# Ten products of constants on TensorE in the last two RWKV chunks of a hybrid decoder block

## The chip, the cores and the metric

The kernel runs on the 8 cores of one Trainium2 chip. Every core runs the same list of instructions over eight chunks of 128 tokens and puts out 128 rows; no core waits for another. The metric is the device time of the slowest core, in microseconds (us). A core has TensorE (PE, matrix products; PEld is its weight load), VectorE (DVE), ScalarE (ACT), GpSimd (POOL) and the queue of SyncE (SP) that issues most DMAs. Four cores lie on each of the two dies.

## The reference

The input is one sequence of 1,024 tokens with 1,024 features. A projection feeds two head groups, gated linear attention (GLA) and RWKV-7; their outputs are projected back, then follow an attention to 256 memory tokens and a SwiGLU feed-forward layer. The part that matters here is the RWKV-7 group: 8 heads of 64, whose state S (64 by 64 for a head) goes through

```
S = S * w_t + (S a_t) b_t^T + v_t k_t^T        y_t = S_t r_t
```

for each token t. The memory tokens' keys and values, `mem_n @ wkv`, do not depend on the sequence and can be computed at any time before the attention.

## The kernel before, in words

The sequence is cut into 8 chunks of 128 tokens (`NC = 8`, `LAST = 7`). For a chunk the recurrence becomes products of 64 by 64 matrices: the grams of keys and decays, the inverse of a triangular matrix by three rounds of merging (`MERGES = (16, 32, 64)`, called levels 0, 1 and 2), the removal (L1255 to L1279) and the state (L1289, L1290). Each engine runs its own list of instructions, written out by hand, in the order in which the Python functions call them. TensorE's list is that of `rwkv_tensor`: `over_chunks` calls `core(c, prev, after, nxt)` for c from 0 to 7, with `prev = c - 1`, `after = c + 1` and `nxt = c + 2` where these exist. In one call TensorE does chunk c's merging, the removal and state of the chunk before, the grams of the chunk after, and the keys of the chunk after that:

- `keys.key_norms`, `keys.logits`, `keys.gates`, `keys.turn_v`, `keys.cumsum`, `keys.bonus`, `keys.turn_keys` are the products of the next keys (L1147, L1132/L1133, L1156, L1165, L1172, L1182, L1192). In the calls with c = 6 and c = 7 there are none, since `nxt` is None.
- `removal` (L1255, L1259, L1266) and `removed` (L1275, L1277, L1279) take 16 records each; a product of float32 operands runs in two passes, and each pass is a record. `removed` waits for DVE, which makes `rwkv_entry` (L1781).
- A level is L1360 for groups a and b, something to fill the wait, then L1394 (L1364, L1367 and L1398 at level 2). ACT and DVE turn and copy in between. The filling at all three levels is `memory.product` (L930), 12 products for the memory's keys or values; L1289 and L1290 stand at level 1.
- L1360 of level 0 waits for the chunk's diagonal blocks, which POOL solves and two DMAs carry (`gathered`).

After the call with c = 7 come `finish(LAST)`, which repeats removal and removed for chunk 7 and makes the outputs (L1297 to L1303), and `close(LAST)` with two products with `pair_ones` (L1315, L1318) and at its end four products of constants (L1321). Then the tail begins: output projection, memory attention and feed-forward layer. It has such products too, in an `idle` of its own (L2081). They multiply the identity by 512 columns of the constants that stay in SBUF (`k.idle = con[:, 0:HALF]`), write a PSUM bank that nobody reads at that point, and no instruction waits for them by a semaphore. What follows them on TensorE stands behind them.

Of the kernel before, what the change touches and what calls it, by code (L numbers as in the profile page):

```python
# [805 lines left out]
def at(steps, name, chunk):  # L806

    return before(steps, chunk) + steps_of(steps, chunk).index(name) + 1
# [286 lines left out]
def blocks(x, width):  # L1095
    if len(x.shape) == 2:
        return x.rearrange("p (n b) -> p n b", b=width)
    return x.rearrange("p h (n b) -> p h n b", b=width)
# [140 lines left out]
def rwkv_tensor(nc, pe, k, t, memory):  # L1239
    mm, bank, const = nc.tensor.matmul, t.bank, k.const  # L1240
# [6 lines left out]
    def removal(c):  # L1247
        pe.wait_ge(t.core_dve, at(CORE_DVE, f"left{LEVELS[-1]}_b", c))
        pe.wait_ge(t.core_act, at(CORE_ACT, "last", c))
        keys.act_prep(c, "keep_k")  # L1250
        pe.wait_ge(memory.by_dve, done_by(MEM_DVE, f"added{c - 1}_1" if c else f"gain{MC - 1}"))
        p, px = t.p[c % HELD], t.px[c % 2]
        for h in range(RH):
            s = slice(h * RN, (h + 1) * RN)
            mm(bank[rows(h), 5, (h // 2) * P:(h // 2) * P + RN], t.tok["a"][c % HELD][HALVES[0], s], p[HALVES[0], h, :],  # L1255
               start=True, stop=True)
        for h in range(RH):
            s = slice(h * RN, (h + 1) * RN)
            ins = mm(bank[rows(h), 5, (h // 2) * P + RN:(h // 2 + 1) * P], t.tok["a"][c % HELD][:, s], px[:, h, :],  # L1259
                     start=True, stop=True)  # L1260
        ins.then_inc(t.fin_pe, 1)
        if c:
            pe.wait_ge(t.fin_dve, at(FIN_DVE, "state_sum", c - 1))
        for h in range(RH):
            s = slice(h * RN, (h + 1) * RN)
            ins = mm(bank[:, 4, s], t.ak[c % HELD][:, h, :], t.tok["v"][c % HELD][:, s], start=True, stop=True)  # L1266
        ins.then_inc(t.fin_pe, 1)

    def removed(c):
        p, px = t.p[c % HELD], t.px[c % 2]  # L1270
        pe.wait_ge(t.fin_act, at(FIN_ACT, "keep_w", c))
        pe.wait_ge(t.fin_dve, at(FIN_DVE, "entered", c))
        outs = [bank[:, 4 + h % 2, (h // 2) * RN:(h // 2 + 1) * RN] for h in range(RH)]
        for h in range(RH):
            mm(outs[h][HALVES[0]], p[HALVES[0], h, :], t.hu[HALVES[0], h, :], start=h < 2, stop=False, skip_group_check=True)  # L1275
        for h in range(RH):
            mm(outs[h][HALVES[1]], px[:, h, :], t.hu[:, h, :], start=h < 2, stop=False, skip_group_check=True)  # L1277
        for h in range(RH):
            ins = mm(outs[h], t.wt[rows(h), h // 2, :], t.entry[rows(h), h // 2, :], start=False, stop=h >= RH - 2,  # L1279
                     skip_group_check=True)  # L1280
        ins.then_inc(t.fin_pe, 1)
# [11 lines left out]
    def outputs(c):  # L1293
        pe.wait_ge(t.fin_act, at(FIN_ACT, "keep_u", c))
        outs = [bank[rows(h), 1, (h // 2) * P:(h // 2 + 1) * P] for h in range(RH)]
        for h in range(RH):
            mm(outs[h], t.entry[rows(h), h // 2, :], t.ar[rows(h), h // 2, 1, :], start=h < 2, stop=False,  # L1297
               skip_group_check=True)
        for h in range(RH):
            mm(outs[h], t.tok["v"][c % HELD][:, h * RN:(h + 1) * RN], t.rk[h // 2][:, h % 2, :], start=False, stop=False,  # L1300
               skip_group_check=True)
        for h in range(RH):
            ins = mm(outs[h], t.hu[:, h, :], t.rb[h // 2][:, h % 2, :], start=False, stop=h >= RH - 2, skip_group_check=True)  # L1303
        ins.then_inc(t.fin_pe, 1)

    def finish(c):
        removal(c)
        removed(c)
        memory.product(pe, LAST, 0, 0)
        outputs(c)  # L1310
        memory.product(pe, LAST, 0, 1)
# [12 lines left out]
    def core(c, prev, after, nxt):  # L1324
        p = t.p[c % HELD]

        def act(name):
            pe.wait_ge(t.core_act, at(CORE_ACT, name, c))

        def dve(name):  # L1330
            pe.wait_ge(t.core_dve, at(CORE_DVE, name, c))

        if after is not None:
            keys.gram_n(after)
        if prev is not None:
            removal(prev)
        if after is not None:
            keys.grams(after)
        if nxt is not None:
            keys.key_norms(nxt)  # L1340
        if prev is not None:
            removed(prev)
        if nxt is not None:
            keys.logits(nxt)

        last = LEVELS[-1]
        last_gram = c if after is None else after
        pe.wait_ge(t.gram_dve, at(GRAM_DVE, "gram3", last_gram))
        pe.wait_ge(t.gathered, SPREAD * (c + 1))
        for lv, width in enumerate(MERGES):  # L1350
            for g in "ab":
                if lv < last:
                    pe.wait_ge(t.gram_pool, at(GRAM_POOL, f"merge{lv}_{g}", c))
                if lv:
                    dve(f"left{lv - 1}_{g}")
                b = JOIN_BANK[g]
                if lv < last:
                    for n, h in enumerate(HEADS[g]):
                        for half in HALVES:
                            ins = mm(blocks(bank[half, b, n * RN // 2:(n + 1) * RN // 2], width), t.merge[half, lv, h, :],  # L1360
                               every_other(p[half, h, :], width, 1), start=True, stop=True)
                else:
                    for n, h in enumerate(HEADS[g]):
                        mm(bank[HALVES[0], b, n * RN:(n + 1) * RN], t.nx[c % 2][HALVES[1], h, :], p[HALVES[1], h, :],  # L1364
                           start=True, stop=True)
                    for n, h in enumerate(HEADS[g]):
                        ins = mm(bank[HALVES[0], LEFT_BANK[g], HALF // 2 + n * RN:HALF // 2 + (n + 1) * RN], p[HALVES[0], h, :],  # L1367
                                 const["ident_64"][HALVES[0], :], start=True, stop=True)
                ins.then_inc(t.core_pe, 1)
            if lv == 0:  # L1370
                if prev is not None:
                    pe.wait_ge(t.fin_act, at(FIN_ACT, "keep_u", prev))
                if c:
                    memory.product(pe, c - 1, 0, 0)
            elif lv == 1:
                if nxt is not None:
                    keys.turn_v(nxt)
                if c:
                    memory.product(pe, c - 1, 0, 1)
                if prev is not None:  # L1380
                    state(prev)
            else:
                if c:
                    memory.product(pe, c - 1, 1, 0)
                else:
                    memory.norm_tensor(pe, 0)
            for m, g in enumerate("ab"):
                act(f"turn{lv}_{g}")
                if lv < last:
                    dve(f"pt{lv}_{g}")  # L1390
                for n, h in enumerate(HEADS[g]):
                    if lv < last:
                        for half in HALVES:
                            ins = mm(bank[half, LEFT_BANK[g], n * RN // 2:(n + 1) * RN // 2],  # L1394
                                     t.qp[half, m, P + n * RN:P + (n + 1) * RN], t.qp[half, m, n * RN // 2:(n + 1) * RN // 2],
                                     start=True, stop=True)
                    else:
                        ins = mm(bank[HALVES[0], LEFT_BANK[g], n * RN:(n + 1) * RN],  # L1398
                                 t.qp[HALVES[0], m, HALF // 2 + n * RN:HALF // 2 + (n + 1) * RN],
                                 t.qp[HALVES[0], m, n * RN:(n + 1) * RN], start=True, stop=True)  # L1400
                ins.then_inc(t.core_pe, 1)
            if nxt is not None:
                if lv == 0:
                    keys.gates(nxt)
                elif lv == 1:
                    keys.cumsum(nxt)
        if prev is not None:
            pe.wait_ge(t.fin_dve, at(FIN_DVE, "state_sum", prev))
        if c:
            memory.product(pe, c - 1, 1, 1)  # L1410
        else:
            memory.norm_tensor(pe, 1)
        if nxt is not None:
            keys.bonus(nxt)
            keys.turn_keys(nxt)
# [1065 lines left out]
```

## Time and profile before

| | us |
|---|---|
| median of 3 runs | 788.61 |
| lowest and highest run | 786.31 and 796.02 |
| profiled execution, its own time | 789.12 |
| its span (slowest core, core 2) | 787.4 |
| spans of the 8 cores | 763.6 to 787.4 |

The profiled execution's time is 0.5 us above the median of the runs. What follows in this document is worked out against 789.12 us, of which 1.7 us lie around the span. The granted TensorE clock is given as a share of full speed: 1.00 is 2.4 GHz and 0.50 is 1.2 GHz. Times of instructions are us from the start of the core's own span, so the same instruction has another time on another core.

### The profile page before, as it was taken

Reading aid. Unit: us, or ns where it says so; the run is one execution under the profiler, and the core shown is the slowest. Engines: PE = TensorE matmul, PEld = TensorE weight load, DVE = VectorE, ACT = ScalarE, POOL = GpSimd, SP = SyncE. Lnnn points to the kernel's source line nnn. Section 1 sums busy time; section 2 is a strip of 40 time slices with the busy share of each in tenths; the row PEclk is TensorE's granted clock in tenths of the full one; section 3 lists DMA queues with packets and bytes.
Section 4 is the critical chain, followed back from the end, with each engine's and each line's share of the span. In section 5 each row is a group of like instructions: output and inputs, shape, how many; then the busy total and the mean of one; then the engine's idle time right before and its main releaser. Section 6 shows DMA issues by size and latency. Waiting matters only on the chain. (4 is left out here: it accounts for less than half of the span.)

```text
span 787.4 us, 14177 instructions; the slowest of 8 cores (763.6 to 787.4 us)
## 1 busy us (share of the span) xinstructions
PE 701.9 (89%) x6016; PEld 590.3 (75%) x6016; DVE 406.6 (52%) x506; ACT 352.1 (45%) x500; POOL 201.1 (26%) x330
## 2 busy tenths in 40 slices
PE   2699999999999986989989898979995788899995
PEld 2588898877778774869778787878983566688884
DVE  1322220123376374665675676763215762689894
ACT  3715131123345344654645555523213562687773
POOL 2832322312114381605071633615000000000000
PEclk9697979999999997567999999999778898999998
DMA  6412111200102105000003003000312990689990
GB/s 198 177 68 84 54 55 53 76 32 27 54 27 74 41 7 218 9 8 12 5 11 117 8 9 117 9 8 12 111 55 56 337 381 27 214 268 333 357 378 27
DMA packets 34081, 81.00 MB, mean 103 GB/s; under 512 B 20433, under 2 KB 21474, under 8 KB 27234
## 3 DMA queue, kind: packets, MB, share of 16 engines
q1 hardware_dynamic: 34018, 80.09, 30.1%
q8 instruction: 48, 0.79, 0.4%
q14 instruction: 15, 0.12, 0.1%
HBM read 78.50 MB, written 1.57 MB: 102 GB/s over the span
## 5 line engine op out<-in xcount | busy, mean ns | idle before, releaser
L418 PE MATMUL banks<-proj_h_hi,proj_w_hi 128*128 128x512 f32 (+2 forms) x344 | 130.9, 380 | 2.8 <-DVE shared L704 2.8
L418 PE MATMUL banks<-proj_h_hi,proj_w_lo 128*128 128x512 f32 (+2 forms) x344 | 128.0, 372 | 0.0
L418 PE MATMUL banks<-proj_h_lo,proj_w_hi 128*128 128x512 f32 (+2 forms) x344 | 127.9, 372 | 0.0
L559 POOL TENSOR_TENSOR proj_w_lo<-proj_w,proj_w_hi 128x512 fp32r<-128x512 f32 x54 | 70.5, 1327 | 172.8 <-ACT proj_w_hi L442 172.6
L2268 DVE TENSOR_TENSOR tail_w_lo<-ring,tail_w_hi 128x2048 fp32r<-128x2048 f32 x45 | 102.4, 2289 | 23.2 <-ACT tail_w_hi L2185 23.1
L2185 ACT CAST tail_w_hi<-ring 128x2048 fp32r<-128x2048 f32 x45 | 85.6, 1911 | 28.2 <-PE tail_bank L2065 13.0
L442 ACT CAST proj_w_hi<-proj_w 128x512 fp32r<-128x512 f32 x54 | 30.8, 618 | 125.5 <-PE banks L418 125.5
L418 PEld LDWEIGHTS banks<-proj_h_hi,proj_w_hi 128*128 128x128 f32 x344 | 68.5, 199 | 15.2 <-DVE shared L704 3.2
L418 PEld LDWEIGHTS banks<-proj_h_hi,proj_w_lo 128*128 128x128 f32 x344 | 68.3, 199 | 10.8
L418 PEld LDWEIGHTS banks<-proj_h_lo,proj_w_hi 128*128 128x128 f32 x344 | 68.4, 199 | 10.2 <-issue 0.2
L1619 POOL TENSOR_TENSOR shared<-shared 64x14 f32<-64x14 f32 (+6 forms) x112 | 37.2, 332 | 149.3 <-DMA shared<-raw_blocks 141.2
L2062 PE MATMUL tail_bank<-tail_w_hi,tail_a_hi 128*128 128x512 f32 (+1 forms) x128 | 49.3, 390 | 9.7 <-ACT tail_w_hi L2185 7.5
L2062 PE MATMUL tail_bank<-tail_w_hi,tail_a_lo 128*128 128x512 f32 (+1 forms) x128 | 48.5, 384 | 0.0
L1622 POOL TENSOR_TENSOR shared<-shared 64x14 f32<-64x14 f32 (+6 forms) x112 | 40.4, 361 | 8.8
L725 DVE TENSOR_TENSOR shared<-banks,rstd 128x1024 f32<-128x1024 f32 x7 | 8.6, 1225 | 57.3 <-PE banks L418 57.3
L2062 PEld LDWEIGHTS tail_bank<-tail_w_hi,tail_a_hi 128*128 128x128 f32 x128 | 24.6, 192 | 17.0 <-issue 8.3
L1192 PE MATMUL banks<-consts,shared 128*128 128x128 f32 x96 | 17.9, 340 | 18.3 <-DVE shared L1730 15.9
L1637 POOL TENSOR_TENSOR shared<-shared,consts 128x256 f32<-128x256 f32 x32 | 33.3, 1069 | 0.0
L2065 PE MATMUL tail_bank<-tail_w_lo,tail_a_hi 128*128 128x512 f32 (+1 forms) x128 | 32.5, 379 | 0.0
L1192 PEld LDWEIGHTS banks<-consts,shared 128*128 128x128 f32 x96 | 13.1, 170 | 22.5 <-DVE shared L1730 18.1
L401 PE MATMUL banks<-consts,z_rwkv 128*128 128x128 f32 x64 | 12.5, 365 | 18.2 <-DMA z_rwkv<-in_x 15.3
L2062 PEld LDWEIGHTS tail_bank<-tail_w_hi,tail_a_lo 128*128 128x128 f32 x128 | 24.7, 193 | 4.4
(348 smaller groups left out, 1489.8 us busy)
## 6 DMA issues: line engine op xcount, KB each, us to landing
ring<-in_units SPq DMA_DIRECT2D x53, 1024.0 KB, 10.0
proj_w<-in_w_in SPq DMA_DIRECT2D x27, 512.0 KB, 3.3
z_rwkv<-in_x SPq DMA_DIRECT2D x8, 512.0 KB, 11.5
raw_blocks<-rwkv_gm SPq DMA_DIRECT2D x40, 8.0 KB, 1.6
rwkv_gm<-solved_blocks SPq DMA_DIRECT2D x40, 8.0 KB, 1.8
consts<-in_consts SPq DMA_DIRECT2D x1, 576.0 KB, 3.8
shared<-raw_blocks SPq DMA_DIRECT2D x8, 64.0 KB, 2.1
solved_blocks<-shared SPq DMA_DIRECT2D x8, 64.0 KB, 1.9
```

Source lines behind the costliest of these rows:

```text
L401: mm = nc.tensor.transpose(turn_b[:, c % 2, f, :], tok[:, c, f * P:(f + 1) * P], k.const["ident"])
L418: mm = nc.tensor.matmul(bank[:, u, h, 0:width], a[:, u, kt, :], b[:, kt, cols], start=(kt == 0 and m == 0), stop=(kt == KD - 1 and m == 2))
L442: nc.scalar.copy(w_hi[:, n % 2, ks], w[:, n % RAW, ks]).then_inc(w_rounded, 1)
L559: nc.gpsimd.tensor_tensor(w_lo[:, n % 2, ks], w[:, n % RAW, ks], w_hi[:, n % 2, ks].bitcast(F32), ALU.subtract).then_inc(w_split, 1)
L1192: ins = nc.tensor.transpose(bank[:, n, f * P:(f + 1) * P], x[:, f, :], k.const["ident"])
L1619: tt(product, y[:, above, j:j + 1].to_broadcast(shape), y[:, j:j + 1, after].to_broadcast(shape), ALU.mult).then_inc(t.solving, 1)
L1622: tt(y[:, above, after], y[:, above, after], product, ALU.add).then_inc(t.solving, 1)
L1637: nc.gpsimd.tensor_tensor(t.merge[:, lv, HS[g], :], t.nmat[:, HS[g], :], masks(k.const[f"merge{width}"], 4), ALU.mult).then_inc(t.gram_poo ...
L2062: mm(bank[:, b, 0:width], a[i * per + kt], whi[:, kt, :], start=(i + kt == 0 and a is hi), stop=False)
L2065: ins = mm(bank[:, b, 0:width], hi[i * per + kt], wlo[:, kt, :], start=False, stop=(i == units - 1 and kt == per - 1))
L2185: copy(w_hi[:, (n - first_unit) % SPLIT, :], raw[:, 0, :]).then_inc(w_rounded, 1)
L2268: tt(w_lo[:, u, :], ring.unit(dve, n, UNIT)[:, 0, :], w_hi[:, u, :].bitcast(F32), ALU.subtract).then_inc(w_split, 1)
```

## The change

Five products are added to each of the calls `core(6, ...)` and `core(7, ...)`, ten in all. A product takes the identity as its stationary operand and 512 columns of constants, and writes bank 6. Two stand between `removed(prev)` and L1360 of level 0, one between L1394 of level 0 and L1360 of level 1, one between L1360 of level 1 and the memory's products, one between L1394 of level 1 and L1364 of level 2. Nothing is removed, and nothing is added to another engine or queue.

```diff
+    def idle(n):
+
+        for _ in range(n):
+            mm(bank[:, 6, :], const["ident"], k.idle, start=True, stop=True)
+
     def finish(c):
...
             removed(prev)
         if nxt is not None:
             keys.logits(nxt)
+        else:
+            idle(2)
...
                 if nxt is not None:
                     keys.turn_v(nxt)
+                else:
+                    idle(1)
                 if c:
                     memory.product(pe, c - 1, 0, 1)
...
                 if nxt is not None:
                     keys.gates(nxt)
                 elif lv == 1:
                     keys.cumsum(nxt)
+            elif lv < last:
+                idle(1)
```

The order below is TensorE's, in the call with c = 7, from the end of `removed(6)` to the first products of the memory at level 0. Rows of one line number and form are put together. Before:

```order
L1266 MATMUL banks<-rwkv_tok_v,shared 128x64 x8
L1275 MATMUL banks<-rwkv_hu,shared 64x64 x8
L1277 MATMUL banks<-rwkv_hu,rwkv_px 64x64 x8
L1279 MATMUL banks<-rwkv_entry,rwkv_wt 128x64 x8
L1360 MATMUL banks<-rwkv_gm,shared 64x32 x16
L930 MATMUL banks<-mem_early_w_hi,mem_early_h_hi 128x256
```

and with the change (L1309 is the added product, L1367 is what was L1360):

```order
L1266 MATMUL banks<-rwkv_tok_v,shared 128x64 x8
L1275 MATMUL banks<-rwkv_hu,shared 64x64 x8
L1277 MATMUL banks<-rwkv_hu,rwkv_px 64x64 x8
L1279 MATMUL banks<-rwkv_entry,rwkv_wt 128x64 x8
L1309 MATMUL banks<-consts 128x512 x2
L1367 MATMUL banks<-rwkv_gm,shared 64x32 x16
L930 MATMUL banks<-mem_early_w_hi,mem_early_h_hi 128x256
```

The two products stand behind the removal and ahead of the first merge; nothing else moved. Further on in the same call, from the end of level 0 into level 1, the changed order has (L1403 is what was L1394):

```order
L1403 MATMUL banks<-rwkv_qp 64x32 x16
L1309 MATMUL banks<-consts 128x512
L1367 MATMUL banks<-rwkv_gm,shared 64x32 x16
L1309 MATMUL banks<-consts 128x512
L930 MATMUL banks<-mem_early_w_hi,mem_early_h_hi 128x256
```

Here one product stands on either side of the merge of level 1. Before, these rows were L1394, L1360 and L930 without them.

## Rows read from the trace of the kernel before

**Rows 1.** The page: busy time of TensorE, and its granted clock in 40 slices.

```profile
PE 701.9 (89%) x6016; PEld 590.3 (75%) x6016; DVE 406.6 (52%) x506; ACT 352.1 (45%) x500; POOL 201.1 (26%) x330
PEclk9697979999999997567999999999778898999998
```

**Rows 2.** Spans and clocks of the cores.

```profile
core 1: 786.9 us, clock 0.917
core 2: 787.4 us, clock 0.908
core 3: 763.6 us, clock 0.934
core 5: 785.5 us, clock 0.918
```

**Rows 3.** Windows of core 2: stretch, length, engines' busy times, granted clock, DMA.

```profile
519.00:545.60 26.60, 26.11 (x442) 23.77 (x438) 13.01 (x37) 7.16 (x17) 7.11 (x23) 0.98 0.05 8
545.60:550.70 5.10, 3.29 (x50) 3.03 (x49) 1.61 (x4) 1.63 (x2) 4.01 (x11) 1.00 0.07 15
550.70:560.90 10.20, 10.20 (x92) 9.69 (x92) 1.74 (x3) 1.11 (x3) 0.00 (x0) 0.50 0.61 212
560.90:578.00 17.10, 15.26 (x261) 13.98 (x260) 7.63 (x16) 5.68 (x12) 0.00 (x0) 1.00 0.09 26
578.00:588.30 10.30, 10.19 (x76) 9.55 (x76) 0.00 (x0) 0.96 (x2) 0.00 (x0) 0.50 0.16 64
```

**Rows 4.** Windows of core 1, at the same two places.

```profile
550.10:560.10 10.00, 10.00 (x91) 9.58 (x92) 1.75 (x3) 1.12 (x3) 0.00 (x0) 0.50 0.64 217
577.40:587.40 10.00, 9.99 (x74) 9.43 (x76) 0.00 (x0) 0.96 (x2) 0.00 (x0) 0.50 0.15 63
```

**Rows 5.** Windows of core 3, from L1275 of the call with c = 7.

```profile
541.20:564.30 23.10, 21.04 (x352) 19.49 (x352) 9.41 (x19) 6.80 (x15) 0.00 (x0) 1.00 0.33 115
564.30:573.60 9.30, 9.25 (x121) 8.60 (x122) 0.00 (x0) 1.55 (x3) 0.00 (x0) 1.00 0.16 66
```

**Rows 6.** Timeline of core 2, TensorE: start, length, line, records, idle before it.

```profile
526.88 0.94 PE L1230 MATMUL banks<-shared 64*128 64x128 f32 x12
527.75 1.14 PE L1275 MATMUL banks<-rwkv_hu,rwkv_gm 64*64 64x64 f32 x16
...
550.68 1.92 PE L1275 MATMUL banks<-rwkv_hu,shared 64*64 64x64 f32 x16 [1.21 <-DVE rwkv_entry L1781]
...
578.11 1.94 PE L1275 MATMUL banks<-rwkv_hu,rwkv_gm 64*64 64x64 f32 x16 [1.21 <-DVE rwkv_entry L1781]
...
591.85 1.02 PE L1315 MATMUL banks<-shared,consts 128*128 128x512 f32 x2
```

**Rows 7.** Timeline of core 3, TensorE, the same instructions.

```profile
518.19 1.14 PE L1275 MATMUL banks<-rwkv_hu,rwkv_gm 64*64 64x64 f32 x16
...
541.22 1.11 PE L1275 MATMUL banks<-rwkv_hu,shared 64*64 64x64 f32 x16 [1.20 <-DVE rwkv_entry L1781]
...
573.58 1.02 PE L1315 MATMUL banks<-shared,consts 128*128 128x512 f32 x2
```

**Rows 8.** Timeline of core 2 in the call with c = 5, around L1147.

```profile
487.79 0.49 PE L1230 MATMUL banks<-shared 64*128 64x128 f32 x4
488.21 1.12 PE L1147 MATMUL banks<-shared,consts 128*128 128x512 f32 x2
489.26 0.91 PE L1275 MATMUL banks<-rwkv_hu,rwkv_gm 64*64 64x64 f32 x12
```

**Rows 9.** Line L1321 of core 2: durations in ns, first and last start.

```profile
L1321 PE MATMUL banks<-consts x8: 590/592/592, 600.2 to 603.2; 128*128 128x512 f32 x8
```

**Rows 10.** Timeline of core 2, level 0 into level 1, call with c = 6.

```profile
533.60 1.12 PE L1394 MATMUL banks<-rwkv_qp 64*64 64x32 f32 x32
534.74 1.12 PE L1360 MATMUL banks<-shared 64*64 64x32 f32 x32
```

**Rows 11.** Timelines of core 6, then core 7: L1360 of level 0, call with c = 7.

```profile
542.55 1.71 PE L1360 MATMUL banks<-rwkv_gm,shared 64*64 64x32 f32 x32 [2.08 <-issue]
540.87 1.12 PE L1360 MATMUL banks<-rwkv_gm,shared 64*64 64x32 f32 x32 [1.11 <-issue]
```

## The prediction, made before the run

> **What bounds the kernel now.** I began with the page. TensorE is busy for 89% of the span, no other engine for more than 52%, and the slices of the clock show dips below full speed nearly throughout [rows 1]. So two things can cost time here: work on TensorE, and the speed at which it runs. The view of the cores comes next: the slowest are cores 1, 2 and 5 at 785.5 to 787.4 us, and core 3 runs the same instructions in 763.6 us at a clock of 0.934 against 0.908 [rows 2]. The metric is the slowest core, so I ask what happens on cores like 1 and 2, and use core 3 as the picture of an undisturbed one.
>
> The windows of core 2 divide the place of the change. In the call with c = 6 TensorE is busy for 26.11 of 26.60 us at 0.98. Then come 5.10 us with 3.29 us busy, still at 1.00. From L1275 on the clock is 0.50 for 10.20 us although TensorE is busy in all of them. It is 1.00 again for 17.10 us, and from the next L1275 on 0.50 for 10.30 us [rows 3]. Core 1 shows the same two falls [rows 4]. Core 3 shows neither: both stretches stand at 1.00 [rows 5]. In all these cases the same idle time stands ahead of L1275, 1.20 or 1.21 us until DVE has made `rwkv_entry` [rows 6, 7]. So a gap of 1.2 us is followed by a fall on some cores and by none on another; where in time it lies decides with it, and the change moves it.
>
> What the two falls cost is read between the same two instructions. From the L1275 of the call with c = 6 to L1315, core 2 takes 591.85 - 527.75 = 64.10 us [rows 6] and core 3 takes 573.58 - 518.19 = 55.39 us [rows 7]. The difference is 8.7 us: the price of two falls, about 4.3 us each.
>
> **What the change adds.** It removes nothing and moves no other instruction against its neighbours. No new wait arises on another engine, and no DMA. The cost is ten products on TensorE, whose price is as follows.
>
> - In a run of such products, eight records (four products, two passes each) start over 603.2 - 600.2 = 3.0 us, which is 0.429 us a pass and 0.86 us a product at full clock [rows 9].
> - A lone one among small products costs more. L1147 has the same form, 128x512 in float32. It starts at 488.21, and L1275 behind it at 489.26, so it takes 1.05 us; without it L1275 starts 0.07 us ahead of the modelled end of L1230, as L1147 itself does here [rows 6, 8]. Hence 1.05 us for the first product of each site.
> - A call has four sites, one of them with a second product: 4 x 1.05 + 0.86 = 5.06 us, and two calls 10.1 us.
>
> Next, what of it hides in waits. TensorE is nearly full in the call with c = 6 [rows 3]. Between L1394 of level 0 and L1360 of level 1 stand about 0.02 us after the modelled end [rows 10]. With the true wait hidden in that modelled end, perhaps 0.2 us at that site and as much ahead of L1364 could be covered; I take off 0.3 us in all. In the call with c = 7, L1360 of level 0 waits on some cores for the solved blocks, 2.08 us on core 6 and 1.11 us on core 7 [rows 11]. There the added products cover a wait. Core 2 has none, since it arrives late at half speed. The slow cores therefore pay **9.8 us** at full clock. Bounds for it: 4.3 us a call (five at 0.86) less the 0.3, which is 8.3 us, and, where a product falls into a stretch at 0.50, twice its price, up to 14 us if four of the ten do.
>
> The Trainium skill gives another price: by "TensorE: Matmul & The Clock Gate", Back-to-back issue gap, a product of 512 columns takes some 216 ns at the full clock. An estimate by that page is 20 passes x 0.216 = 4.3 us for the whole change. The rows disagree with it for float32, 429 ns a pass [rows 9], and the sum goes by the rows.
>
> **What it may give back.** The products end up ahead of L1275 in time, not in the gap before it: on the slow cores the first L1275 comes 4.9 us later against everything that precedes the call with c = 6, the second 9.8 us later. Cores 1 and 2 fall at the same L1275 in both places [rows 3, 4], so they have come to the same timing, and a shift of 4.9 us is large against the 0.2 us by which they can differ there. I therefore expect the first fall to go or to be much shorter. It may be shorter for a second reason: the two products at the first site come straight behind L1279, and on core 2 the clock came back while the large products L930 ran, after 10.20 us in which mostly small ones had run [rows 3, 6]. Large products that stand 1.9 us earlier may bring it back earlier. The second fall has no added product behind it, since `finish` has none; there only the timing helps, and I expect it to stay on most cores, by and large at its full price.
>
> So the sum for the slow cores: 9.8 added, 4.3 back for the first fall, and 0.5 back for the second (between 0 and 4.4, nearest to nothing, since core 2's two falls are alike). That is +5.0 us, from 789.1 to 794.1 us for the profiled kind of execution. It stands 0.5 us above the median of the runs, so the forecast for a median is **793.5 us**. Cores that are faster now, 6 and 7 for instance, gain the covered wait and stay behind the slowest by more than 5 us, if they fall no oftener than before. The tail takes what it is given: nothing in it starts by the clock on the wall, and I put no gain there.
>
> **The rivals.**
>
> 1. *The clock is not touched.* Both falls stay where they are, with the same length. Then the whole addition is paid: 789.1 + 9.8 = 798.9, about 798.5 us. For it: the falls follow the gap ahead of L1275 on cores 1 and 2, and the change leaves this gap alone. Against it: core 3 has the gap without a fall [rows 5, 7].
> 2. *Both falls go.* All cores run this stretch like core 3: 9.8 - 8.7 = +1.1 us, 790 us. For it: the two L1275 lie 27.43 us apart on core 2 and one such distance grows by 4.9 us, so that what helps the first could help the second.
> 3. *Faster than before.* Busy TensorE at four sites keeps the clock up in both calls and the core enters the close and the tail in the timing of core 3. Then the stretch gives +1.1 us as in rival 2, and the tail gives too: from L1315 to the end core 2 needs 787.4 - 591.85 = 195.5 us and core 3 763.6 - 573.58 = 190.0 us [rows 2, 6, 7]. The sum is 1.1 - 5.5 = -4.4 us, 784.5 us. It decides from the point where what the tail gives is more than 1.1 us. The Trainium skill speaks for this direction: "TensorE: Matmul & The Clock Gate", Part 1, says that the slow clock is the default and that sustained activity releases it. By that rule, the trace agrees only in part: core 2 was busy for 10.20 of 10.20 us and stood at 0.50 [rows 3].
> 4. *More falls.* The shifted timing makes the clock fall where it does not now (core 3 shows that a core can be free of them, and it may lose this), and added products run at half speed: +9.8, and 5 us more for those products, 804 us.
> 5. *No cost.* The products lie in waits that I do not see on the slow cores, 789 us. TensorE's 26.11 of 26.60 us speak against it [rows 3].
>
> **How the numbers follow.** Chances: the forecast 0.42, rival 1 0.20, rival 2 0.14, rival 3 0.08, rival 4 0.12, rival 5 0.04. The three runs before lie between 786.3 and 796.0 us, so each case carries some 3 us of its own to either side. The range of **785 to 801 us** takes in the forecast, rivals 1, 2 and 5 and about half of rival 3; it leaves out rival 4 and the tails. Two per cent, about what a measurement of this kernel can tell from no change, is 15.8 us: 772.8 to 804.4 us. Only rival 4 can pass the upper limit, with about half of its chance, and nothing that I have worked out reaches the lower one. That makes faster 0.02, within 0.91, slower 0.07. The likely sign within the two per cent is slower: the forecast and rivals 1 and 4 together hold 0.74.
>
> **What would show each step.** In the changed kernel's trace: ten products in twenty records of L1309, starts 0.43 to 0.53 us apart at full clock, and from L1279 to L1367 (what was L1360) of the call with c = 6 about 1.9 us more than before. If the clock was full, the L1275 of the call with c = 7 stands 23.1 + 4.9 = 28 us behind that of c = 6 (core 3's distance before was 23.03 us, [rows 7]). The windows from both L1275 on tell whether the clock falls: forecast, not or under 5 us at the first, about 10 us at the second. From the L1275 of c = 6 to L1315 the slowest core should need 64.1 + 5.0 = 69.1 us; rival 1 gives 73.9, rival 2 65.2, rival 4 more than 75. The waits of cores 6 and 7 ahead of L1360 should be gone.
>
> The prediction fails if the slowest core is decided elsewhere, by falls in the close or the tail that differ from run to run; if the price of a lone product is not that of L1147; or if the timing at which cores 1 and 2 arrive, which I take as shared and kept, is different in each execution.

## The result and the profile after

The changed kernel takes 792.75 us (median of 20 runs), the kernel before 788.24 us (median of 20). The ratio is 1.0059, with a 95% interval of 1.0042 to 1.0077: slower by 0.6%, within the two per cent. In some executions of every kernel here the cores of a die show a lower granted clock and the whole takes some per cent longer; the ratios, and the runs that are said to count below, leave these out. The forecast was 793.5 us. The sum behind it was made for one profiled execution, and there it did less well: the profiled execution of the changed kernel took 795.94 us, 6.8 us more than that of before, where +5.0 us were forecast, and the two falls of the clock did not behave as the sum had them.

The page of the changed kernel, its busy times and the clock in 40 slices, answers to [rows 1]:

```profile
span 794.2 us, 14217 instructions; the slowest of 8 cores (778.0 to 794.2 us)
PE 712.6 (90%) x6036; PEld 592.8 (75%) x6036; DVE 402.6 (51%) x506; ACT 352.0 (44%) x500; POOL 195.7 (25%) x330
PEclk9797979999999996669999769999889889999998
```

There are 20 records more, and 10.7 us more of busy time on TensorE. The spans by core answer to [rows 2]:

```profile
core 1: 786.7 us, clock 0.933
core 3: 790.7 us, clock 0.921
core 6: 794.2 us, clock 0.911
core 7: 778.0 us, clock 0.933
```

The slowest core is now core 6. Its windows from the L1275 of the call with c = 6 to L1320 (what was L1315) answer to [rows 3]; the columns are the same:

```profile
528.20:555.70 27.50, 25.73 (x364) 21.08 (x362) 9.89 (x25) 6.80 (x15) 11.16 (x33) 1.00 0.11 16
555.70:557.60 1.90, 1.86 (x30) 1.83 (x31) 1.71 (x3) 0.00 (x0) 0.00 (x0) 1.00 1.00 423
557.60:564.40 6.80, 6.80 (x41) 4.03 (x40) 0.00 (x0) 0.59 (x1) 0.00 (x0) 0.50 0.42 173
564.40:586.40 22.00, 20.21 (x300) 17.02 (x299) 7.63 (x16) 6.21 (x14) 0.00 (x0) 1.00 0.07 23
586.40:588.30 1.90, 1.88 (x30) 1.83 (x31) 0.00 (x0) 0.00 (x0) 0.00 (x0) 1.00 0.73 306
588.30:595.20 6.90, 6.90 (x50) 6.25 (x47) 0.00 (x0) 0.96 (x2) 0.00 (x0) 0.51 0.01 2
```

The clock still falls twice. It falls 1.9 us behind the start of L1275 and not at it, and it stays at 0.50 for 6.8 us, where it was 10.2 us before. Core 7 does not fall at either place:

```profile
518.00:545.40 27.40, 25.67 (x363) 21.02 (x362) 9.69 (x25) 6.80 (x15) 11.14 (x33) 1.00 0.13 23
545.40:573.00 27.60, 25.71 (x363) 21.12 (x363) 9.39 (x19) 6.80 (x15) 0.00 (x0) 1.00 0.22 83
573.00:582.20 9.20, 9.20 (x120) 8.52 (x121) 0.00 (x0) 1.55 (x3) 0.00 (x0) 1.00 0.16 66
```

The timeline of core 6, TensorE, shows the added products (L1309) at full and at half clock, and the same waits ahead of L1275 as in [rows 6]:

```profile
528.19 1.14 PE L1275 MATMUL banks<-rwkv_hu,rwkv_gm 64*64 64x64 f32 x16
...
531.37 1.99 PE L1309 MATMUL banks<-consts 128*128 128x512 f32 x4
533.29 1.12 PE L1367 MATMUL banks<-shared 64*64 64x32 f32 x32
...
555.74 1.11 PE L1275 MATMUL banks<-rwkv_hu,shared 64*64 64x64 f32 x16 [1.20 <-DVE rwkv_entry L1792]
...
558.01 1.97 PE L1279 MATMUL banks<-rwkv_entry,rwkv_wt 64*128 64x64 f32 x16
559.92 3.78 PE L1309 MATMUL banks<-consts 128*128 128x512 f32 x4
...
586.42 1.11 PE L1275 MATMUL banks<-rwkv_hu,rwkv_gm 64*64 64x64 f32 x16 [1.21 <-DVE rwkv_entry L1792]
...
598.70 0.59 PE L1320 MATMUL banks<-shared,consts 128*128 128x512 f32 x1
```

From the L1275 of c = 6 to L1320 core 6 takes 598.70 - 528.19 = 70.5 us. Core 2 took 64.1 us before [rows 6], so 6.4 us of the 6.8 us that the span has gained lie in this stretch. The slowest core of either execution reaches the stretch at almost the same time, core 2 at 527.8 us before and core 6 at 528.2 us now. That is chance: in the second execution core 6 stood at half clock for 23.9 us from 445.0 us on, in a part of the program that the change does not touch, and cores 1 and 2 reach the stretch at 518.9 and 519.1 us. By core, the stretch takes 64.3 us on cores 0 and 7 (no fall), 67.5 us on core 1 (one fall), and 70.4 to 70.5 us on the other five (two falls).

In what follows, "the first place" is the L1275 of the call with c = 7, "the second place" is the last L1275, and "the stretch" runs from the L1275 of c = 6 to the first product with `pair_ones` (L1315 before). A core falls at a place if its clock goes to 0.50 between 0.4 us ahead of the start of that L1275 and 5 us behind it.

### The profile page after: what moved, and what is told of

It reads as the page before. It is cut to its first block and busy times, and to the rows that moved or that the text cites. A ratio compares the mean times of both kernels' runs of the same rounds, so it can differ in the third digit from the quotient of the medians.

```text
span 794.2 us, 14217 instructions; the slowest of 8 cores (778.0 to 794.2 us)
## 1 busy us (share of the span) xinstructions
PE 712.6 (90%) x6036; PEld 592.8 (75%) x6036; DVE 402.6 (51%) x506; ACT 352.0 (44%) x500; POOL 195.7 (25%) x330
## 5 line engine op out<-in xcount | busy, mean ns | idle before, releaser
L559 POOL TENSOR_TENSOR proj_w_lo<-proj_w,proj_w_hi 128x512 fp32r<-128x512 f32 x54 | 70.5, 1328 | 172.8 <-ACT proj_w_hi L442 172.5
L418 PEld LDWEIGHTS banks<-proj_h_lo,proj_w_hi 128*128 128x128 f32 x344 | 68.5, 199 | 10.2 <-issue 0.2
L2073 PEld LDWEIGHTS tail_bank<-tail_w_hi,tail_a_hi 128*128 128x128 f32 x128 | 24.8, 194 | 17.1 <-issue 8.3
L1192 PE MATMUL banks<-consts,shared 128*128 128x128 f32 x96 | 15.7, 306 | 14.6 <-DVE shared L1741 12.1
L1648 POOL TENSOR_TENSOR shared<-shared,consts 128x256 f32<-128x256 f32 x32 | 27.7, 897 | 0.0
L2076 PEld LDWEIGHTS tail_bank<-tail_w_lo,tail_a_hi 128*128 128x128 f32 x128 | 23.5, 192 | 4.6
L741 DVE TENSOR_TENSOR proj_raw<-banks,rstd 128x1024 f32<-128x1024 f32 x9 | 11.0, 1225 | 30.9 <-PE banks L418 30.9
```

The costliest lines, as they stand in the source:

```text
L418: mm = nc.tensor.matmul(bank[:, u, h, 0:width], a[:, u, kt, :], b[:, kt, cols], start=(kt == 0 and m == 0), stop=(kt == KD - 1 and m == 2))
L559: nc.gpsimd.tensor_tensor(w_lo[:, n % 2, ks], w[:, n % RAW, ks], w_hi[:, n % 2, ks].bitcast(F32), ALU.subtract).then_inc(w_split, 1)
L1192: ins = nc.tensor.transpose(bank[:, n, f * P:(f + 1) * P], x[:, f, :], k.const["ident"])
L1648: nc.gpsimd.tensor_tensor(t.merge[:, lv, HS[g], :], t.nmat[:, HS[g], :], masks(k.const[f"merge{width}"], 4), ALU.mult).then_inc(t.gram_poo ...
L2073: mm(bank[:, b, 0:width], a[i * per + kt], whi[:, kt, :], start=(i + kt == 0 and a is hi), stop=False)
L2076: ins = mm(bank[:, b, 0:width], hi[i * per + kt], wlo[:, kt, :], start=False, stop=(i == units - 1 and kt == per - 1))
```

## The experiments

All compare with the kernel before on the same chip. Few of the executions in these sets count, of the kernel before no more than two in the first two sets, so the ratios are weak, and the weight lies on the stretch, which all eight cores show in each profile. Line numbers differ a little between these kernels; I name the instructions by their lines in the kernel before.

### Half of the change: the call with c = 6 alone

```diff
-        else:
+        elif c == 6:
             idle(2)
```

and the same condition at the other two places.

> The five products stand only in the call with c = 6; the call with c = 7 is as before. Theory T (timing): what changed the falls is that everything behind comes 4.6 us later (the distance of the two L1275 rose from 23.0 to 27.6 us). Then the fall behind the L1275 of c = 7 is already as in the changed kernel, begins some 2 us behind the start of L1275 instead of at it, and lasts under 10 us or is missing on some cores; the stretch from the L1275 of c = 6 to L1315 is 64 to 67 us on the slow cores. Rival N (neighbouring work): only the two products directly behind L1279 shorten the fall. Then this kernel has the falls of before, 10.2 us each, and pays 4.6 us: 68.7 us for the stretch. Slowest core against before: T +1 to +3 us, N +4.6 us.

Measured: the ratio is 0.999 (0.993 to 1.005), which rests on five runs of this kernel and two of the kernel before. The profiled execution took 824.4 us, and its cores 4 and 5 reach the stretch at 558.8 and 556.0 us, the others at 514.7 to 522.6 us. On all eight cores the two L1275 of c = 6 and c = 7 lie 27.54 or 27.55 us apart, 4.6 us more than before. At the first place four cores fall 0.8 to 1.3 us behind the start of L1275, one 1.6 us behind it, and three not at all. On three cores it lasts longer than on any core before. Windows of core 2, around its fall:

```profile
546.30:547.60 1.30, 1.30 (x21) 1.23 (x21) 1.30 (x3) 0.00 (x0) 0.00 (x0) 0.99 0.55 158
547.60:564.70 17.10, 17.10 (x197) 16.17 (x197) 2.15 (x8) 3.34 (x8) 0.00 (x0) 0.50 0.33 103
```

Both theories missed something. The later start is there without any product in the call with c = 7, so it comes from the 4.6 us of delay, as theory T had it. The length is not: it is 10.2 or 17.1 us on four of the five cores that fell and 6.8 us on core 7, and it is 6.8 us on all six in the changed kernel. The stretch takes 62.7 to 69.9 us, the highest being near N's 68.7.

### The other half: the call with c = 7 alone

The condition is `c == 7` at the same three places.

> The five products stand only in the call with c = 7. Theory T: the first L1275 keeps its time, so the first fall begins at L1275 as before; the second one comes 4.6 us later and changes. Rival N: the first fall is shortened from 10.2 to about 6.8 us, since the two products stand in it, and the second stays at 10.2 us. The stretch from the L1275 of c = 6 to L1315: T 66 to 69 us, N 64.1 + 4.6 - 1.7 = 67.0 us, with the difference in where the falls lie. If the two products run at half clock they take 3.4 to 3.8 us instead of 1.9 us.

Measured: in four runs, of which two count, 790.7 and 794.9 us; no ratio with an interval came out. Five cores fall at the first place and four at the second. Windows of core 2:

```profile
547.70:557.90 10.20, 10.18 (x68) 7.31 (x68) 1.78 (x3) 0.59 (x1) 0.00 (x0) 0.50 0.63 214
557.90:579.90 22.00, 20.19 (x301) 17.01 (x299) 7.63 (x16) 6.21 (x14) 0.00 (x0) 1.00 0.09 23
579.90:581.80 1.90, 1.90 (x31) 1.83 (x32) 0.00 (x0) 0.00 (x0) 0.00 (x0) 1.00 0.73 306
581.80:588.60 6.80, 6.80 (x49) 6.22 (x47) 0.00 (x0) 0.96 (x2) 0.00 (x0) 0.50 0.01 2
```

The first fall begins at L1275 and lasts 10.2 us, although the two products stand in it. So the products next to the fall do not shorten it when it begins at L1275, which speaks against rival N. The second one begins 1.9 us behind L1275 and lasts 6.8 us, with no added product near it, as in the changed kernel. The stretch takes 67.4 to 67.5 us on four of the five, within theory T's 66 to 69 us and near rival N's 67.0 us, so its length alone does not tell them apart. Together with the first half: a delay moves the start of the fall against the program. The length is less clear. Late falls were short, 6.8 us, in the changed kernel and at this second place; in the first half, where none of the added products followed, late falls lasted 6.8 to 17.1 us. What sets the length stays open.

### The idle time itself: one product in each wait ahead of L1275

```diff
     def finish(c):
         removal(c)
+        idle(1)
         removed(c)
...
+        if after is None:
+            idle(1)
         if prev is not None:
             removed(prev)
```

None of the ten products is in it; the two stand between L1266 and L1275, where TensorE waits for DVE.

> The kernel before, with one such product in the wait between L1266 and L1275, in the call with c = 7 and once more behind the last chunk: two products in all, none of the ten. The wait is 1.21 us and a lone product takes 1.05 us, so by its price it costs nothing. Theory G (the gap): the falls behind L1275 come from the 1.2 us in which TensorE is idle there. Then no core falls at either place, and the stretch from the L1275 of c = 6 to L1315 is 55.5 us on all cores instead of 64.1 on the slow ones: the slowest core gains 5 to 8 us, to about 782 us. Rival S (the small products): the long series of small products around the gap makes the clock fall, and one product more does not help: falls of 10 us stay on most cores, time as before within 1 us.

It ran three times. For the second:

> The kernel with two products in the two waits ahead of L1275 once more, for its time. Theory G (the idle time ahead of L1275 makes the clock fall there): the slowest core gains 5 to 8 us against the kernel before, ratio 0.990 to 0.994. Rival S (the time is decided by falls elsewhere, in the close and the tail, and what one place saves another loses): ratio 0.997 to 1.003, although the stretch from the L1275 of c = 6 to L1315 is shorter.

and for the third:

> The kernel with the two products in the waits ahead of L1275 a third time, beside the one with five, for its time against the kernel before: ratio 0.990 (between 0.985 and 0.995) if the falls at L1275 are what it saves; 0.997 to 1.003 if other falls take their place.

Measured: ratios of 0.978 (0.970 to 0.985), 0.993 (0.984 to 1.002) and 0.979 (0.972 to 0.986). The first two rest on two runs each of the kernel before (783.4 and 794.8 us; 783.1 and 787.2 us), the third on five that all lie high (794.9 to 801.6 us), so the first and the third may show the gain too large. Of this kernel's own 14 runs that count, 11 lie between 776.4 and 781.3 us and three between 787.6 and 789.5 us; against the median of 788.2 us in the set of the result the 11 are about 1% lower. The ratio is below 1 in each set, though the second interval reaches past 1. The third lies outside the expected 0.985 to 0.995. The size of the gain, between 0.7 and 2.2%, stays uncertain.

The timeline of core 2 in the first of the three sets shows the product in the wait:

```profile
533.74 2.00 PE L1266 MATMUL banks<-rwkv_tok_v,shared 128*128 128x64 f32 x16
535.58 1.08 PE L1309 MATMUL banks<-consts 128*128 128x512 f32 x2
536.95 0.76 PE L1275 MATMUL banks<-rwkv_hu,shared 64*64 64x64 f32 x10 [0.29 <-DVE rwkv_entry L1789]
```

The wait shrinks from 1.21 to 0.29 us and L1275 comes no later: 22.95 us behind the L1275 of c = 6, as before. And its windows:

```profile
514.00:536.90 22.90, 21.91 (x356) 19.69 (x354) 9.79 (x25) 6.80 (x15) 11.23 (x33) 1.00 0.07 11
536.90:560.00 23.10, 22.00 (x355) 19.80 (x356) 9.44 (x19) 6.80 (x15) 0.00 (x0) 1.00 0.34 112
560.00:569.20 9.20, 9.20 (x121) 8.52 (x122) 0.00 (x0) 1.55 (x3) 0.00 (x0) 1.00 0.18 73
```

In the three profiles, 24 cores, none falls within 5 us behind either L1275; before, 4 of 8 did at the first place and 7 of 8 at the second. The stretch takes 55.2 to 56.7 us on 19 of the 24. Theory G holds and rival S falls. What the expectation left out: on 5 of the 24 cores the clock falls 5.5 to 7 us behind the L1275 of c = 7, for 3.4 or 10.2 us. Core 0 of the first set, and below it core 5 of the third, which does not fall:

```profile
544.15 1.11 PE L1279 MATMUL banks<-rwkv_entry,rwkv_wt 64*128 64x64 f32 x16
547.09 1.12 PE L1368 MATMUL banks<-rwkv_gm,shared 64*64 64x32 f32 x32 [1.83 <-issue]
...
548.04 1.12 PE L1368 MATMUL banks<-rwkv_gm,shared 64*64 64x32 f32 x32 [0.93 <-issue]
```

Core 0 waits 1.83 us ahead of the first merge for the solved blocks, and its clock falls at 548.7 us. The five cores that fall waited 1.13 to 1.92 us there, the 19 others at most 0.93 us. The kernel before shows the same on the cores of [rows 11]: cores 6 and 7 waited 2.08 and 1.11 us there, and both fell 5.6 us behind that L1275; of the six others none waited longer than 0.47 us there and none fell so late. So a second wait in the same stretch is followed by falls as the first is, which speaks for theory G again. In all 24 cores the same product stands ahead of L1275, so these falls go with the length of the wait and not with whether a product was added.

### The changed kernel with the waits filled as well

The same two products in addition to the ten.

> The changed kernel with the same two products in the two waits ahead of L1275, twelve in all. Theory G: no fall in this stretch on any core; it takes 64.3 us everywhere (the value of the cores without a fall in the changed kernel) instead of 70.5 us, and the slowest core gains about 5 us on the changed kernel: 788 us, as before the change. Rival S: 70.5 us on the cores that fall, time as the changed kernel.

Measured: the ratio to the kernel before is 1.009 (0.991 to 1.027), which does not tell the two theories apart; the four runs that count lie between 789.3 and 800.3 us, where 788 us was expected. The profile says more: on all eight cores the stretch takes 64.3 us, and no core falls in it. Windows of core 3:

```profile
525.30:552.90 27.60, 26.70 (x367) 21.38 (x366) 9.88 (x25) 6.80 (x15) 11.41 (x33) 1.00 0.12 18
552.90:580.40 27.50, 26.60 (x365) 21.30 (x365) 9.27 (x19) 6.80 (x15) 0.00 (x0) 1.00 0.23 88
580.40:589.60 9.20, 9.20 (x120) 8.52 (x121) 0.00 (x0) 1.55 (x3) 0.00 (x0) 1.00 0.16 66
```

64.3 us is also what the cores without a fall take in the changed kernel. It gives the price of the ten products clear of any fall: 64.3 - 55.2 = 9.1 us, and of the two falls in the changed kernel: 70.5 - 64.3 = 6.2 us. The expected gain of 5 us on the changed kernel shows in the stretch alone; no measured time shows it.

### A control: the same two products behind the removal

```diff
         removal(c)
         removed(c)
+        idle(1)
         memory.product(pe, LAST, 0, 0)
```

and likewise behind `removed(prev)` for c = 7. The waits ahead of L1275 stay idle.

> A control: the same two products, but directly behind L1279 in the call with c = 7 and behind the last removal, so that the two waits of 1.21 us ahead of L1275 stay idle. Theory G: the falls at L1275 stay as in the kernel before (on most cores, 10 us or, with the product in them, somewhat shorter), and the products cost about 1 us each: the stretch from the L1275 of c = 6 to L1315 is 64 to 66 us on the slow cores. Rival M (any large product near the place does it): the falls go as they do with the products in the waits, 57 to 58 us.

Measured: two runs of five count, 782.4 and 789.6 us, too few for an interval, and the first of them lies close to the times with the waits filled. The times do not decide here; the profile does. In it 6 of 8 cores fall at the first place and 8 of 8 at the second, within 2 us of L1275. The stretch takes 60.9 to 68.9 us. Core 5, with its idle wait and its fall:

```profile
538.21 1.59 PE L1275 MATMUL banks<-rwkv_hu,shared 64*64 64x64 f32 x16 [1.21 <-DVE rwkv_entry L1789]
539.73 1.97 PE L1277 MATMUL banks<-rwkv_hu,rwkv_px 128*64 128x64 f32 x16
541.63 1.97 PE L1279 MATMUL banks<-rwkv_entry,rwkv_wt 64*128 64x64 f32 x16
543.53 2.07 PE L1309 MATMUL banks<-consts 128*128 128x512 f32 x2
```

```profile
538.60:559.10 20.50, 20.50 (x209) 17.95 (x206) 3.01 (x8) 3.35 (x8) 0.00 (x0) 0.50 0.30 106
```

Rival M falls: the same work behind the removal instead of ahead of L1275 prevents nothing. The falls were partly longer than G expected, 13.7 us on three cores and 20.5 us on two, so one product directly behind L1279 did not end them either, and the stretch went past the expected 64 to 66 us. The last row shows TensorE busy in all of these 20.50 us at 0.50. The Trainium skill says in "TensorE: Matmul & The Clock Gate", Part 1, that sustained activity releases the slow clock. The trace does not agree with it over these 20.50 us.

### More waits filled

First, the two products ahead of L1275 and one in the wait ahead of L1192 for the keys of chunks 1 to 7, nine in all:

```diff
         nc, pe, k, t, bank, mm = self.nc, self.pe, self.k, self.t, self.t.bank, self.nc.tensor.matmul
+        if c:
+            self.act_prep(c, "up")
+            for _ in range(1):
+                mm(bank[:, 7, :], k.const["ident"], k.idle, start=True, stop=True)
         self.dve_prep(c, "decayed")
```

> The same two products ahead of L1275, and in each call with c = 0 to 5 one more in the wait ahead of L1192 (for the keys of chunks 2 to 7), seven or eight in all. That wait is 1.5 us or more, a product takes 1.05 us. Theory G, carried over: the falls of 3.4 us at L1192 go or get rarer on the slow cores, which lose about 1.7 us in each; the L1275 of c = 6, at 525 to 528 us on the slow cores of before, comes at 515 to 520 us on all; slowest core another 2 to 5 us less than with the two products alone. Rival: the falls at L1192 stay, as the wait there is longer than the product, and the six products cost up to 0.3 us each: time as with the two alone, or 1 to 2 us more.

Measured: 0.996 (0.987 to 1.005). The L1275 of c = 6 comes at 514.4 to 525.4 us, no earlier than with the two products alone (513.5 to 524.7 us in the same set), and four cores still fall at the last L1192, where three do with the two products alone. For that place the rival was right: the wait there is still 1.7 to 2.7 us long. For the keys of chunks 4 to 6 it was not. There a fall begins within 2 us of L1192 in 5 of 24 cases, against 21 of 24 with the two products alone in the same set, where the wait is 1.5 to 2.9 us. What this gained was lost elsewhere: core 0, the slowest, has none of these falls but stands at half clock for 23.9 us from 445.0 us on, and four cores fall behind the wait ahead of L1360, which is 1.16 to 3.09 us long on them (core 5, with 1.31 us, does not fall). Two or three products in the wait ahead of L1192 were not tried.

Second, the two products ahead of L1275, one more between L1279 and L1360 of the call with c = 7, and two behind L1315:

> The two products ahead of L1275 as before, and further ones in other waits of the same stretch: one between L1279 and L1360 of the call with c = 7, where TensorE waited up to 2.1 us for the solved blocks, and two behind L1315, where it waits 1.9 us for the memory's weights. Five in all. Theory G: the falls left behind the first L1275 (at the wait for the blocks) and the one at the close go too; since the wait ahead of L1360 differs by core (0 to 2 us), the product there costs up to 1 us where it is short, and the gain is 0 to 3 us over the two products alone. From L1315 to the end 190 us on the cores that start it early, instead of 190 to 196. Rival: the waits there are no cause of falls, or others follow behind; then the time is that of the two products alone plus 1 us.

Measured: 0.981 (0.973 to 0.989), beside 0.979 for the two alone on the same chip. The timeline of core 2 around the product ahead of L1360:

```profile
555.14 1.11 PE L1279 MATMUL banks<-rwkv_entry,rwkv_wt 64*128 64x64 f32 x16
556.18 1.12 PE L1309 MATMUL banks<-consts 128*128 128x512 f32 x2
557.51 1.12 PE L1371 MATMUL banks<-rwkv_gm,shared 64*64 64x32 f32 x32 [0.20 <-issue]
```

No core falls anywhere in the stretch, but it takes 56.2 to 58.0 us on all eight, since the product costs up to 1 us where the wait was short. From L1315 to the end it is 188.9 to 196.7 us, as wide as before, where 190 us was expected. So the falls in the stretch can all be removed, and nothing is gained over two products. What decides the slowest core then lies mostly ahead of the stretch: the cores reach it between 511.2 and 530.1 us, 18.8 us apart, and the slowest, core 2, is the last to do so. It stood at half clock here:

```profile
443.80:471.10 27.30, 26.12 (x250) 22.56 (x251) 9.85 (x15) 10.98 (x19) 10.18 (x33) 0.50 0.08 11
```

In 7 of the 11 profiles the slowest core is the one that reaches the stretch last. None of the experiments asks what begins that long fall.

## Why the time came out near the forecast, step by step

- **The price of the products.** Forecast 4.9 us a call, 9.8 us in all. Measured 27.55 - 22.95 = 4.6 us a call and 9.1 to 9.2 us in all. The first site costs what L1147 said: from L1309 to L1367 are 533.29 - 531.37 = 1.92 us, forecast 1.05 + 0.86. The lone products cost less than 1.05 us each. By the starts on core 3 before and core 7 now, the one ahead of L1360 of level 1 costs 0.97 us, the one behind it 0.86 us, and the one ahead of L1364, where TensorE had waited 0.21 us, costs 0.78 us. An estimate by the 216 ns that the Trainium skill gives ("TensorE: Matmul & The Clock Gate", Back-to-back issue gap) would have made it 4.3 us. The trace does not agree: a float32 pass takes 429 ns here [rows 9].
- **The first fall.** Forecast: gone or under 5 us on most cores, 4.3 us back. This step failed. Six of eight cores fall, for 6.8 us. By core 6 the fall costs (586.42 - 555.74) - 27.5 = 3.2 us, against 4.4 us before: 1.2 us back. The shift of 4.6 us was real and did move the start of the fall against the program, but only to 1 to 2 us behind L1275; the idle wait ahead of it, which the experiments tie to the fall, was not touched. I had argued that core 3 has the same wait without a fall, and drew from it that another timing would do. It does on some cores (0 and 7), and not on the rest. Nor was the timing shared and kept, as the prediction took it: cores 1 and 2 reached the stretch 8 to 9 us earlier than before. Core 3, its picture of an undisturbed core, now falls at both places.
- **The second fall.** Forecast: as long as before, 0.5 us back. This step failed too, the other way. It lasts 6.8 us and costs 12.28 - 9.23 = 3.05 us, against 13.74 - 9.23 = 4.51 us before: 1.5 us back. Three cores have none; before it was one.
- **The sum.** 9.1 - 1.2 - 1.5 = +6.4 us against +5.0 us forecast, and the stretch gives the same, 70.5 - 64.1 = +6.4 us, where 69.1 us had been named for it. The first fall gave back 3.1 us less than forecast, the second 1.0 us more, and the products cost 0.7 us less, so the error of the sum is small because its terms partly offset each other.
- **The median.** It rose by 4.5 us, less than the profiled executions differ, and so lies nearer to the +5.0 us than the sum behind it does. That is luck. The slowest core of a run need not be one with both falls: in the profiled execution the stretch differs by 6.2 us between cores, and the time at which they reach it by 10.3 us. Which core falls how often in unprofiled runs was not measured, so this explanation of the 2 us is argued, not shown.
- **The rivals.** Rival 1 (the whole price, 73.9 us in the stretch) and rival 2 (65.2 us) both describe the cores only in part: two cores of eight had rival 2's outcome, none rival 1's. Of rival 4, falls where there were none, core 3 is a case, but the count at the first place rose from four to six cores while that at the second sank from seven to five, and no core came near its 75 us. Rival 5 falls with the 9.1 us paid. The waits ahead of L1360 on cores 6 and 7 are gone, as forecast; that core 6 would stay well behind the slowest was not borne out, it is the slowest. Rival 3's mechanism, TensorE kept busy so that the clock stays up, works where a product stands in the wait ahead of L1275; the change does not put any there. The gain in the tail that this rival adds is not seen: with the two products the cores need 189.9 to 196.4 us from L1315 on in the second set, against 190.0 to 197.6 us before.

## What to carry to other kernels

In this kernel, filler for the clock belonged in the idle time ahead of the instruction at which the clock falls; there it cost nothing as long as it was shorter than the wait (1.05 us in 1.21 us), and two products did what ten elsewhere did not. Behind the wait or in a full stretch a product cost 0.8 to 1.05 us and mostly shifted the fall. Count what a filler costs from a lone product of its own form in the trace, and read the falls core by core, since the slowest core sets the time and its neighbour may show none. Look first at where the slowest core fell behind: here the cores were already 14 us apart when they reached the stretch that was being mended.

## What the runs showed of the chip beyond that

A wait of about 1.2 us on TensorE between small products was followed by 1.2 GHz on 11 of 16 occasions in the kernel before and on 14 of 16 in the control. With a product in the wait, which left 0.29 us of it on nearly all cores, it was followed by 1.2 GHz on none of 48 in the three sets with two products. In these three profiles a wait of 1.13 to 1.92 us ahead of the first merge was followed by a fall on all five cores that had one, and a wait of 0 to 0.93 us on none of 19. With the same instructions in the same order, and at the same place, falls lasted 6.8 to 17.1 us in the kernel with the first half of the change and 10.2 to 20.5 us in the control; no run here shows what sets the length. A product of 512 columns in float32 takes two passes of 0.43 us in a run of such products at 2.4 GHz; from the start of two of them to the start of what follows it took 1.92 us at 2.4 GHz and 3.71 us at 1.2 GHz.
